# Two plain jobs in place of three at the start of each layer's up projection

## The chip, the cores and the metric

One core of one Trainium2 chip. The time is device microseconds of one execution; the kernel before took 2035.41 us, median of 3 runs (2034.48 to 2036.59).

## The reference

A two-layer encoder trunk on two batches of 512 tokens with width 1024, float32. The change touches only the up projection of the gated MLP behind each layer's mixer:

```python
def conv_gated_ffn(h, w_up, conv_w, conv_b, w_down):
    a = h @ w_up                      # 1024 x 5632
    a = conv_general_dilated(a, conv_w, padding 1, width 3, depthwise) + conv_b
    gate, val = jnp.split(a, 2, axis=-1)
    return (jax.nn.silu(gate) * val) @ w_down

def trunk(x, ...):                    # for both batches
    for i in range(2):
        x = x + mixer_i(rmsnorm(x, ...))
        x = x + conv_gated_ffn(rmsnorm(x, ffn_norm_g[i]), ...)
```

## The kernel before

**Precision.** Every product of float32 matrices is made as three fast matmuls: each operand is split into a high part (fp32r, made by ACT with a Copy) and the low rest (value minus high, made by DVE at L1460, "lo"), and PE adds high x high, high x low, low x high (`triple`, L795 to L797). Weights go in as the stationary 128x128 tile, activations as 512 columns.

**Jobs.** The up projection has 22 jobs a layer (`NUP`), one for each 128 gate columns and the 128 value columns that belong to them. With both batches, a job is a 2x2 block product: weight quarters A11, A12, A21, A22 (rows: gate or value columns; columns: lower or upper half of the 1024 inputs), activation quarters (halves of the inputs by batch). The first `PLAIN` jobs are plain: four entries A11 to A22, each 24 matmuls (2 batches x 4 tiles x 3), 96 in all. Each uses the activations before the norm factor, and `scaled(j, half)` (L1701) multiplies the four finished PSUM banks by the factor of each token, two banks at a time. The other jobs (`NWIN`) are done with seven products P1, P2, P6, P5, P7, P3, P4 of 12 matmuls each, 84 in all. For these the activations must exist as normed sums of quarters, each 128x2048, high and low: P1 and P2 are normed quarters themselves (`norm`, then `norm_lo(k)` in eight pieces of 512), P5, P6, P7, P4 are differences that POOL makes (L2043, L2046, L2047, L2050), P3 a quarter again; `part(o, ...)` splits them (L1236 on ACT, lo on DVE). They are made once a layer while the plain jobs run. For each such job POOL also makes four 128x512 sums of the weights, S1, S2, S4, S3 (`s_sum`, L2035); S1 is the weight of P5, S2 of P6, S4 of P3, S3 of P7. S2 needs S1, S4 needs S2.

**Order.** Every engine has its queue written out by hand; engines meet only by semaphores. `hi(n)` (ACT, L1192) and `w_lo(n)` (DVE) split the weight of entry n into a ring of 4 places; place n is free when product n-4 is done, and PE's entry n waits for `w_lo(n)`. `first_jobs` holds the order on ACT and DVE while the plain jobs run, `up_job(j)` that of each seven-product job, with a branch for `j == PLAIN`, the first of them. PE's `product` waits, in the first such job, for the activation parts (`b_lo`, `READY`: P1 4, P5 5, P2 9, P6 10, P3 11, P7 12, P4 13 increments) and always for three copies that ACT makes of PSUM banks: P6 for `copy_t1` (L1201), P7 for `copy_u2` (L1206), P3 for `copy_p5` (L1212). `copy_t1` writes over the norm factors of batch 0, so in the first seven-product job it waits until all scalings are done.

**Behind a job.** `mid` (ACT, L1228), two `taps` (DVE, L1729 and L1732), `gate` (silu, ACT, L1233) and `gated_hidden` (DVE, L1738) turn its banks into the hidden rows, which SP stores. A later job's P1 and P2 wait for these. SP loads the weights of job j+2 into the buffer of job j when its last split is done, and two jobs behind the first seven-product job it loads x back (`j == PLAIN + 2`).

**POOL's order before**, a layer: the norm of one quarter (L2039), the differences for P5 (L2043), P6 (L2046), P7 (L2047), P4 (L2050), then S1, S2, S4, S3 of the first seven-product job, then the sums of each later job, each behind the split of the entry that used its place before.

Of the kernel before, what the change touches and what calls it, by code (L numbers as in the profile page):

```python
# [34 lines left out]
KD = D // P  # L35
# [43 lines left out]
OPENS = (True, True, False, True, False, False, False)  # L79
NOP = 7  # L80
NUP = FT
PLAIN = 3
NWIN = NUP - PLAIN
HALFK = 4

# [29 lines left out]
def build(nc, xT, w_qkv, w_o, w_in, w_out, w_up, w_down, wsT, bs, vec, dist, squares, yT):  # L115
    with ExitStack() as ctx:
# [858 lines left out]
        def _(act):  # L975
# [197 lines left out]
            def ffn(layer):  # L1173
# [57 lines left out]
                def gate(j, s):  # L1231
                    act.wait_ge(cv_done, (u0 + j) * 4 + 2 * s + 1)
                    A(bank[:, banks(j)[1 + s]], yg[:, s], ACT.Silu).then_inc(silu, 1)  # L1233
# [9 lines left out]
                def first_jobs():  # L1243

                    hi(2)
                    hi(3)
                    hi(4)
                    act.wait_ge(st_col, layer + 1)
                    A(rstd_col[:].rearrange("p s c -> p (s c)"), bank[:, 6, 0:NS * NT], ACT.Sqrt, scale=1.0 / D,
                      bias=eps[:, 0:1]).then_inc(st_root, 1)  # L1250
                    act.wait_ge(x_out, 16 * KD * (layer + 1))
                    act.wait_ge(xg_lo, KD + 32 * layer + 16)
                    for k in range(HALFK):
                        A(x[:, k, 1], x[:, k, 1], ACT.Copy, scale=col(G_FFN + layer * KD + k)).then_inc(b_gain, 1)
                    hi(5)
                    for s in range(NS):
                        act.wait_ge(st_row, layer * NS + s + 1)
                        A(rstd[:, s], bank[:, 5 - s], ACT.Copy).then_inc(st_copy, 1)
                    for k in range(KD):
                        act.wait_ge(b_norm, layer * 12 + k + 1)  # L1260
                        A(bh[(P1, P2)[k // HALFK]][:, k % HALFK], x[:, k, 0], ACT.Copy).then_inc(b_hi, 1)
                    hi(6)
                    mid(0, 0)
                    mid(0, 1)
                    mid(0, 2)
                    gate(0, 0)
                    hi(7)
                    mid(0, 3)
                    act.wait_ge(b_t, layer * 4 + 1)
                    part(P5, x[:, 0:HALFK, 0])  # L1270
                    gate(0, 1)
                    hi(8)
                    mid(1, 0)
                    hi(9)
                    gate(1, 0)
                    hi(10)
                    mid(1, 1)
                    mid(1, 2)
                    hi(11)
                    gate(1, 1)  # L1280
                    mid(1, 3)
                    hi(12)
                    hi(13)
                    act.wait_ge(prod, w0 + POS[PLAIN - 1, A21] + 1)
                    act.wait_ge(b_t, layer * 4 + 2)
                    part(P6, x[:, 0:HALFK, 0])
                    hi(14)
                    act.wait_ge(b_norm, layer * 12 + 12)
                    part(P3, x[:, HALFK:KD, 1])
                    mid(2, 0)  # L1290
                    act.wait_ge(prod, w0 + POS[PLAIN - 1, A22] + 1)
                    act.wait_ge(b_t, layer * 4 + 3)
                    part(P7, x[:, 0:HALFK, 1])
# [159 lines left out]
        def _(dve):  # L1453
# [211 lines left out]
            def ffn(layer):  # L1665
# [17 lines left out]
                def part(o, src, n):  # L1683

                    dve.wait_ge(b_hi, layer * NB + n)
                    lo(bl[o][:], src, bh[o][:]).then_inc(b_lo, 1)
# [58 lines left out]
                def first_jobs():  # L1745

                    w_lo(2)
                    w_lo(3)
                    w_lo(4)
                    dve.wait_ge(st_root, layer + 1)  # L1750
                    V.reciprocal(rstd_col[:], rstd_col[:]).then_inc(st_rec, 1)
                    dve.wait_ge(st_rec, layer + 1)
                    for s in range(NS):
                        V.tensor_tensor(mem["dg"][:, s], ident[:].unsqueeze(1).to_broadcast([P, NT, P]),
                                        rstd_col[:, s].unsqueeze(2).to_broadcast([P, NT, P]), ALU.mult) \
                            .then_inc(st_diag, 1)
                    w_lo(5)
                    dve.wait_ge(st_copy, layer * NS + 1)
                    dve.wait_ge(x_out, 16 * KD * (layer + 1))
                    for k in range(KD):  # L1760
                        norm(k, 0, bank[:, 5])
                    dve.wait_ge(st_copy, (layer + 1) * NS)
                    for k in range(HALFK, KD):
                        norm(k, 1, bank[:, 4])
                    scaled(0, 0)
                    w_lo(6)
                    for k in range(HALFK):
                        norm_lo(k)
                    scaled(0, 1)
                    taps(0, 0)  # L1770
                    taps(0, 1)
                    w_lo(7)
                    taps(0, 2)
                    part(P5, x[:, 0:HALFK, 0], 9)
                    gated_hidden(0, 1)
                    taps(0, 3)
                    gated_hidden(0, 0)
                    w_lo(8)
                    scaled(1, 0)
                    for k in range(HALFK, KD):  # L1780
                        norm_lo(k)
                    w_lo(9)
                    taps(1, 0)
                    w_lo(10)
                    scaled(1, 1)
                    taps(1, 1)
                    w_lo(11)
                    taps(1, 2)
                    gated_hidden(1, 1)
                    taps(1, 3)  # L1790
                    w_lo(12)
                    gated_hidden(1, 0)
                    w_lo(13)
                    part(P6, x[:, 0:HALFK, 0], 10)
                    scaled(2, 0)
                    w_lo(14)
                    part(P3, x[:, HALFK:KD, 1], 11)
                    scaled(2, 1)
                    taps(2, 0)
                    w_lo(15)  # L1800
                    taps(2, 1)
                    part(P7, x[:, 0:HALFK, 1], 12)

                def up_job(j):
# [195 lines left out]
        def _(pool):  # L2000
# [18 lines left out]
            def ffn(layer):  # L2019
# [24 lines left out]
                pool.wait_ge(b_norm, layer * 12 + 12)  # L2044
                pool.wait_ge(b_lo, layer * NB + READY[P5])
                G.tensor_tensor(x[:, 0:HALFK, 0], x[:, HALFK:KD, 1], x[:, 0:HALFK, 0], ALU.subtract).then_inc(b_t, 1)  # L2046
                G.tensor_tensor(x[:, 0:HALFK, 1], x[:, HALFK:KD, 1], x[:, 0:HALFK, 1], ALU.subtract).then_inc(b_t, 1)  # L2047
                pool.wait_ge(b_t, layer * 4 + 2)
                pool.wait_ge(b_lo, layer * NB + READY[P2])
                G.tensor_tensor(x[:, HALFK:KD, 0], x[:, HALFK:KD, 0], x[:, 0:HALFK, 0], ALU.subtract).then_inc(b_t, 1)  # L2050
                for kind in (S1, S2, S4, S3):
                    s_sum(PLAIN, kind, None)


# [79 lines left out]
```

## Time and profile before

| | |
|---|---|
| median of 3 runs | 2035.41 us |
| profiled execution | 2035.61 us, span 2033.8 us, mean granted clock 0.998 |
| PE | busy 2003.8 us (99%), 9316 matmuls |
| DVE | 1245.3 us (61%) |
| ACT | 942.6 us (46%) |
| POOL | 340.8 us (17%) |
| DMA | 97 GB/s mean |

Busy time of PE counts each matmul from its start to its end, and these overlap; the distance of starts in the timeline is what a matmul costs. The span runs from the first to the last instruction, the execution's own time a little beyond both ends. A timeline row has start and duration in us, engine, line, operation, output and inputs with their sizes; "[1.11 <-DVE spl L1460]" is idle time of the engine before the instruction and what ended it. For a row with xN, the duration goes from the first start to the last end.

### The profile page before, as it was taken

The page shows a single profiled execution, that of the slowest core. Times are in us where ns is not written, and L with a number is a line of the kernel's source. Part 1 is how long each engine was busy: PE and PEld are TensorE (multiplying, and loading weights), DVE is VectorE, ACT ScalarE, POOL GpSimd, SP SyncE. Part 2 cuts the span into 40 slices and gives each one's busy share as a digit, 9 for nine tenths or more (in the row PEclk, how much of TensorE's full clock was granted, in tenths as well). Part 3 has the DMA queues.
Part 4 walks back from the last instruction along what each step waited for, and adds up shares of the span by engine and source line. Part 5 has one row for each costly group of instructions (what it writes and reads, how often), then busy time and mean ns, then how long its engine had stood idle before and what let it go on. Part 6 is the DMA issues. An engine that isn't in the chain of part 4 may idle for free.

```text
span 2033.8 us, 24674 instructions
## 1 busy us (share of the span) xinstructions
PE 2003.8 (99%) x9316; PEld 1652.9 (81%) x9316; DVE 1245.3 (61%) x1687; ACT 942.6 (46%) x1445; POOL 340.8 (17%) x238
## 2 busy tenths in 40 slices
PE   8999899999999999999999999999999999999999
PEld 8988567887888888888888888788788888888887
DVE  5288785588777777634536244549877777753433
ACT  6243697645554555423424522334554554542221
POOL 0022100352222222000102000215323223200000
PEclk9999999999999999999999999999999999999999
DMA  5111000412433232444443211141252232244444
GB/s 174 32 42 31 28 17 9 147 53 87 157 88 94 68 89 73 150 150 140 146 160 109 78 42 32 52 145 48 77 176 80 77 93 81 77 156 151 144 141 175
DMA packets 193646, 196.50 MB, mean 97 GB/s; under 512 B 32768, under 2 KB 147968, under 8 KB 193536
## 3 DMA queue, kind: packets, MB, share of 16 engines
q1 hardware_dynamic: 193392, 194.81, 30.7%
q8 instruction: 71, 1.16, 0.2%
q14 instruction: 39, 0.32, 0.1%
q10 hardware_dynamic: 144, 0.21, 0.0%
HBM read 159.33 MB, written 35.65 MB: 96 GB/s over the span
## 4 chain that ended last, share of the span: by engine, by line
PE 82%; issue 12%; DVE 4%; ACT 2%; POOL 0%; POOLq 0%; ACTq 0%; DVEq 0%
PE bank L795 21%; PE bank L796 21%; PE bank L797 21%; PE bank L551 4%; PE bank L553 4%; PE bank L552 4%; PE bank L653 1%; PE bank L655 1%; PE bank L654 1%; PE bank L736 1%; DVE bl L1460 1%; PE bank L717 1%; PE bank L933 1%; PE bank L704 1%; DVE spl L1460 0%
## 5 line engine op out<-in xcount | busy, mean ns | idle before, releaser
L795 PE MATMUL bank<-bh,spl 128*128 128x512 f32 x1064 | 415.1, 390 | 4.5 <-DVE spl L1460 4.3
L796 PE MATMUL bank<-bl,spl 128*128 128x512 f32 x1064 | 414.1, 389 | 0.0
L797 PE MATMUL bank<-bh,spl 128*128 128x512 f32 x1064 | 414.0, 389 | 0.0
L795 PE MATMUL bank<-hid_h,down_h 128*128 128x512 f32 x704 | 273.9, 389 | 0.0
L796 PE MATMUL bank<-hid_l,down_h 128*128 128x512 f32 x704 | 273.9, 389 | 0.0
L797 PE MATMUL bank<-hid_h,down_l 128*128 128x512 f32 x704 | 273.9, 389 | 0.0
L1460 DVE TENSOR_TENSOR hid_l<-hid_w,hid_h 128x1024 fp32r<-128x1024 f32 x88 | 107.8, 1225 | 269.4 <-ACT hid_h L1343 269.4
L795 PEld LDWEIGHTS bank<-bh,spl 128*128 128x128 f32 x1064 | 199.7, 188 | 50.5 <-issue 7.4
L797 PEld LDWEIGHTS bank<-bh,spl 128*128 128x128 f32 x1064 | 199.7, 188 | 41.7
L796 PEld LDWEIGHTS bank<-bl,spl 128*128 128x128 f32 x1064 | 199.7, 188 | 41.1
L1343 ACT ACTIVATE hid_h<-hid_w 128x1024 fp32r<-128x1024 f32 x88 | 93.2, 1059 | 297.7 <-DMA down_w<-w_down 297.7
L1460 DVE TENSOR_TENSOR spl<-raw,spl 128x512 fp32r<-128x512 f32 x138 | 107.4, 780 | 127.8 <-ACT spl L1192 127.8
L2035 POOL TENSOR_TENSOR sums<-raw 128x512 f32<-128x512 f32 x76 | 100.0, 1316 | 405.8 <-DVE spl L1460 396.3
L797 PEld LDWEIGHTS bank<-hid_h,down_l 128*128 128x128 f32 x704 | 132.2, 188 | 27.4
L795 PEld LDWEIGHTS bank<-hid_h,down_h 128*128 128x128 f32 x704 | 132.2, 188 | 27.4
L796 PEld LDWEIGHTS bank<-hid_l,down_h 128*128 128x128 f32 x704 | 132.2, 188 | 27.3
L1460 DVE TENSOR_TENSOR spl<-sums,spl 128x512 fp32r<-128x512 f32 x152 | 105.1, 691 | 59.6 <-ACT spl L1192 59.6
L1192 ACT ACTIVATE spl<-sums 128x512 fp32r<-128x512 f32 x152 | 95.7, 630 | 92.4 <-PE bank L797 92.4
L1233 ACT ACTIVATE bank<-gate_out 128x512 f32<-128x512 f32 x88 | 52.7, 599 | 117.2 <-DVE gate_out L1732 117.2
L551 PE MATMUL bank<-act2h,mwh 128*128 128x512 f32 x224 | 88.2, 394 | 1.7 <-DVE act2l L1460 1.5
L1192 ACT ACTIVATE spl<-raw 128x512 fp32r<-128x512 f32 x138 | 85.1, 621 | 8.9 <-DMA raw<-w_up 4.7
L552 PE MATMUL bank<-act2l,mwh 128*128 128x512 f32 x224 | 87.2, 389 | 0.0
(217 smaller groups left out, 3765.3 us busy)
## 6 DMA issues: line engine op xcount, KB each, us to landing
raw<-w_up SPq DMA_DIRECT2D x88, 512.0 KB, 5.3
hid_w<-hidden_kept SPq DMA_DIRECT2D x88, 512.0 KB, 3.5
hidden_kept<-hidden SPq DMA_DIRECT2D x88, 256.0 KB, 2.3
down_w<-w_down SPq DMA_DIRECT2D x88, 256.0 KB, 3.8
x_kept<-x SPq DMA_DIRECT2D x16, 512.0 KB, 6.9
x<-x_kept SPq DMA_DIRECT2D x16, 512.0 KB, 8.5
gws<-w_in SPq DMA_DIRECT2D x32, 256.0 KB, 3.1
qws<-w_qkv SPq DMA_DIRECT2D x24, 256.0 KB, 3.8
```

The source lines that it names most:

```text
L551: mm(out, wh, ah, start=first, stop=False)
L552: mm(out, wh, al, start=False, stop=False)
L553: return mm(out, wl, ah, start=False, stop=last)
L653: mm(o, xh, gwh[:, sl % 4], start=(k == 0), stop=False)
L795: mm(out, wh, ah, start=first, stop=False, skip_group_check=True)
L796: mm(out, wh, al, start=False, stop=False, skip_group_check=True)
L797: return mm(out, wl, ah, start=False, stop=last, skip_group_check=True)
L1192: A(mem["spl"][n % RING][:, 0], src, ACT.Copy).then_inc(sp_hi, 1)
L1233: A(bank[:, banks(j)[1 + s]], yg[:, s], ACT.Silu).then_inc(silu, 1)
L1343: A(m["hh"][:], m["hw"][:], ACT.Copy).then_inc(d_hi, 1)
L1460: return V.tensor_tensor(out, whole, f(high), ALU.subtract)
L2035: G.tensor_tensor(out, a, b, op).then_inc(w_sum, 1)
```

## The change

`PLAIN` goes from 3 to 2, so that 2 plain and 20 seven-product jobs stand where 3 and 19 stood, and the entries of the jobs behind are numbered anew. In `first_jobs` of ACT and DVE the evictions of one plain job go, and the splits of the activation parts, which stood among those of job 2, now stand among those of job 1. POOL's S1 and S2 of the first seven-product job go from behind the last difference to between the differences for P6 and P7.

```diff
@@ -79,7 +79,7 @@
 OPENS = (True, True, False, True, False, False, False)
 NOP = 7
 NUP = FT
-PLAIN = 3
+PLAIN = 2
 NWIN = NUP - PLAIN
 HALFK = 4
 
@@ -1270,24 +1270,14 @@
                     part(P5, x[:, 0:HALFK, 0])
                     gate(0, 1)
                     hi(8)
-                    mid(1, 0)
                     hi(9)
-                    gate(1, 0)
-                    hi(10)
-                    mid(1, 1)
-                    mid(1, 2)
-                    hi(11)
-                    gate(1, 1)
-                    mid(1, 3)
-                    hi(12)
-                    hi(13)
                     act.wait_ge(prod, w0 + POS[PLAIN - 1, A21] + 1)
                     act.wait_ge(b_t, layer * 4 + 2)
                     part(P6, x[:, 0:HALFK, 0])
-                    hi(14)
+                    hi(10)
                     act.wait_ge(b_norm, layer * 12 + 12)
                     part(P3, x[:, HALFK:KD, 1])
-                    mid(2, 0)
+                    mid(1, 0)
                     act.wait_ge(prod, w0 + POS[PLAIN - 1, A22] + 1)
                     act.wait_ge(b_t, layer * 4 + 3)
                     part(P7, x[:, 0:HALFK, 1])
@@ -1780,25 +1770,13 @@
                     for k in range(HALFK, KD):
                         norm_lo(k)
                     w_lo(9)
+                    part(P6, x[:, 0:HALFK, 0], 10)
+                    w_lo(10)
+                    part(P3, x[:, HALFK:KD, 1], 11)
+                    scaled(1, 1)
                     taps(1, 0)
-                    w_lo(10)
-                    scaled(1, 1)
+                    w_lo(11)
                     taps(1, 1)
-                    w_lo(11)
-                    taps(1, 2)
-                    gated_hidden(1, 1)
-                    taps(1, 3)
-                    w_lo(12)
-                    gated_hidden(1, 0)
-                    w_lo(13)
-                    part(P6, x[:, 0:HALFK, 0], 10)
-                    scaled(2, 0)
-                    w_lo(14)
-                    part(P3, x[:, HALFK:KD, 1], 11)
-                    scaled(2, 1)
-                    taps(2, 0)
-                    w_lo(15)
-                    taps(2, 1)
                     part(P7, x[:, 0:HALFK, 1], 12)
 
                 def up_job(j):
@@ -2044,11 +2022,13 @@
                 pool.wait_ge(b_norm, layer * 12 + 12)
                 pool.wait_ge(b_lo, layer * NB + READY[P5])
                 G.tensor_tensor(x[:, 0:HALFK, 0], x[:, HALFK:KD, 1], x[:, 0:HALFK, 0], ALU.subtract).then_inc(b_t, 1)
+                for kind in (S1, S2):
+                    s_sum(PLAIN, kind, None)
                 G.tensor_tensor(x[:, 0:HALFK, 1], x[:, HALFK:KD, 1], x[:, 0:HALFK, 1], ALU.subtract).then_inc(b_t, 1)
                 pool.wait_ge(b_t, layer * 4 + 2)
                 pool.wait_ge(b_lo, layer * NB + READY[P2])
                 G.tensor_tensor(x[:, HALFK:KD, 0], x[:, HALFK:KD, 0], x[:, 0:HALFK, 0], ALU.subtract).then_inc(b_t, 1)
-                for kind in (S1, S2, S4, S3):
+                for kind in (S4, S3):
                     s_sum(PLAIN, kind, None)
```

## Rows read from the trace of the kernel before

**Rows 1.** Windows: stretch, its us, each engine's busy us (count), PEclk, DMA.

```profile
447.50:469.20 21.70, 21.70 (x97) 17.99 (x96) 18.15 (x22) 9.99 (x13) 10.92 (x5) 1.00 0.23 68
469.20:490.80 21.60, 19.83 (x85) 15.47 (x85) 20.51 (x25) 12.31 (x17) 7.15 (x4) 1.00 0.06 18
```

**Rows 2.** Timeline of PE: start, duration, line, operands, [idle before].

```profile
447.50 0.39 PE L795 MATMUL bank<-act2h,spl 128*128 128x512 f32 x1
...
469.26 0.39 PE L795 MATMUL bank<-bh,spl 128*128 128x512 f32 x1
...
474.70 0.39 PE L795 MATMUL bank<-bh,spl 128*128 128x512 f32 x1
...
490.81 0.47 PE L795 MATMUL bank<-bh,spl 128*128 128x512 f32 x1 [1.11 <-DVE spl L1460]
```

**Rows 3.** Timeline of DVE, layer 0, 397 to 490 us.

```profile
397.62 0.75 DVE L1476 SCALAR_TENSOR_TENSOR act2l<-x,vectors,act2h 128x512 fp32r<-128x512 f32 x1 [0.43 <-ACT act2h L1158]
...
439.10 2.55 DVE L1460 TENSOR_TENSOR spl<-raw,spl 128x512 fp32r<-128x512 f32 x1
...
441.58 1.29 DVE L1701 TENSOR_TENSOR bank<-bank,rstd 128x512 f32<-128x512 f32 x2
...
442.77 5.72 DVE L1460 TENSOR_TENSOR bl<-x,bh 128x512 fp32r<-128x512 f32 x4
...
448.41 0.68 DVE L1460 TENSOR_TENSOR spl<-raw,spl 128x512 fp32r<-128x512 f32 x1
...
465.97 2.29 DVE L1460 TENSOR_TENSOR bl<-x,bh 128x2048 fp32r<-128x2048 f32 x1 [1.26 <-ACT bh L1236]
...
472.18 1.29 DVE L1701 TENSOR_TENSOR bank<-bank,rstd 128x512 f32<-128x512 f32 x2
...
473.38 0.74 DVE L1729 SCALAR_TENSOR_TENSOR gate_out<-bank,vectors,gate_out 128x511 f32<-128x511 f32 x1
...
474.83 0.68 DVE L1460 TENSOR_TENSOR spl<-sums,spl 128x512 fp32r<-128x512 f32 x1
...
485.37 1.18 DVE L1460 TENSOR_TENSOR spl<-raw,spl 128x512 fp32r<-128x512 f32 x1
...
489.97 0.69 DVE L1460 TENSOR_TENSOR spl<-raw,spl 128x512 fp32r<-128x512 f32 x1 [0.18 <-ACT spl L1192]
```

**Rows 4.** Timeline of POOL, layer 0, 436 to 457 us.

```profile
436.49 4.61 POOL L2046 TENSOR_TENSOR x<-x 128x2048 f32<-128x2048 f32 x1 [4.74 <-DVE bl L1460]
...
441.07 5.07 POOL L2047 TENSOR_TENSOR x<-x 128x2048 f32<-128x2048 f32 x1
...
448.63 4.94 POOL L2050 TENSOR_TENSOR x<-x 128x2048 f32<-128x2048 f32 x1 [2.50 <-DVE bl L1460]
...
453.53 1.74 POOL L2035 TENSOR_TENSOR sums<-raw 128x512 f32<-128x512 f32 x1
...
455.35 1.30 POOL L2035 TENSOR_TENSOR sums<-sums,raw 128x512 f32<-128x512 f32 x1
```

**Rows 5.** Timeline of ACT, layer 0, 464 to 474 us.

```profile
464.02 1.92 ACT L1236 ACTIVATE bh<-x 128x2048 fp32r<-128x2048 f32 x1 [1.64 <-PE bank L797]
...
473.57 0.60 ACT L1201 ACTIVATE rstd<-bank 128x512 f32<-128x512 f32 x1 [1.55 <-DVE bank L1701]
```

**Rows 6.** Timeline of DVE, end of layer 0's down projection.

```profile
1075.20 1.41 DVE L1476 SCALAR_TENSOR_TENSOR act2l<-x,vectors,act2h 128x512 fp32r<-128x512 f32 x1
1076.53 1.78 DVE L1476 SCALAR_TENSOR_TENSOR act2l<-x,vectors,act2h 128x512 fp32r<-128x512 f32 x1
```

**Rows 7.** Timeline of POOL in the same stretch.

```profile
1076.20 1.56 POOL L2009 TENSOR_TENSOR sumsq<-sumsq,gate_out 128x512 f32<-128x512 f32 x1
```

**Rows 8.** Windows of PE alone, attention stage, around its longest idle time.

```profile
233.00:235.50 2.50, 0.00 (x0) 0.51 0.00 0
235.50:239.50 4.00, 3.87 (x17) 0.50 0.00 0
239.50:244.00 4.50, 4.50 (x34) 0.96 0.00 0
```

## The prediction

> **What bounds the kernel now.** I read the page's busy shares first: PE 99% busy, DVE 61%, ACT 46%, POOL 17%, so a matmul taken away counts in full unless PE then waits. Next the timeline of PE where the up projections begin. Matmuls start every 0.227 us: from 469.26 (P1 of the first seven-product job) to 474.70 (P6) are 24 of them, 5.44 us [rows 2]. Their 0.39 us durations overlap, and the price is the pitch. Then the windows of two stretches: while the last plain job runs (447.5 to 469.2) PE has no idle time; in the first seven-product job DVE is busy 20.5 of 21.6 us and PE only 19.8 [rows 1]. There PE waits for DVE: P1 of the next job starts at 490.81, marked as released by DVE's split [rows 2]. Without stalls it would start at 469.26 + 84 x 0.2267 = 488.30, so this layer loses 2.5 us at the change from plain jobs to seven products. Layer 1 repeats the whole stretch 956.0 us later, stall for stall. Last the timelines of DVE, POOL and ACT there, since the change cuts 21.76 us of PE time from the front of DVE's and POOL's preparation.
>
> **What goes.** A plain job is 96 matmuls, a seven-product one 84. 12 x 0.2267 = 2.72 us a layer, 5.4 us in all, on the path in full. The jobs stay 22, so mids, taps, gates, weight transfers and stores keep their number; a layer gets three weight splits more on ACT and DVE, three copies on ACT and four sums on POOL, and one addition less. From the fifth job on these lie beside full PE rows as for every seven-product job, cost 0. SP's order is the same by job: the transfer for job 3 stands behind the store of job 0, a whole job ahead of its need; x comes back one job earlier, at the same distance from the plain jobs. Both cost 0 too; were the weights late, each us late would be one of PE.
>
> **What sets the new stretch.** Job 1 ends at 447.50 as before [rows 2]; the edits act only behind it, except for S1 and S2 on POOL. The seven-product job needs, in PE's order: P2 needs the last of norm_lo(4 to 7) and w_lo(9); P6 needs copy_t1, which waits for scaled(1,1), and w_lo(10). In DVE's new order scaled(1,1) stands behind w_lo(9), part(P6), w_lo(10) and part(P3). Before, DVE waited 1.26 us before part(P6) at 465.97 because ACT had to wait for PE [rows 3, 5]: it was ahead of PE. Now it comes to that place from w_lo(9), which even before started at 448.41, behind job 1's end at 447.50.
>
> The second ingredient is the exclusion of POOL and DVE. A lo of DVE (two operands in SBUF) that takes 0.68 alone took 2.55 at 439.10, until the POOL subtraction of 436.49 + 4.61 = 441.10 was over; four at 442.77 took 5.72 around the next one [rows 3, 4]. When POOL has the next instruction ready and DVE waits, DVE gets in first: 441.07 took 5.07, 0.5 of them waiting, and 453.53 took 1.74 against 1.30 [rows 4]. When DVE has two in a row and POOL waits, POOL gets in between: POOL asked at 1076.20 during DVE's operation, took 1.56 (1.30 and 0.26 waiting), and DVE's next at 1076.53 took 1.78 against 0.75 for the same operation alone [rows 3, 6, 7]; four such turns follow one another there. So with both busy they alternate, one instruction each. The operations on PSUM (scaled 1.29 for two, taps) aren't held up [rows 3].
>
> The Trainium skill ("SBUF — State Buffer", Who interferes with whom) says that a DVE instruction with two SBUF inputs and a GpSimd instruction that reads SBUF exclude each other, and that the order of issue decides who blocks. The rows agree on the exclusion. Who is next when both wait it leaves to that order; read as first asked, first served, it gives the alternation and the same sum, while a DVE that kept the pair over its queue gives the second case below.
>
> **The sum, layer 0.** Prices: lo of 512 0.60 (pitch; 0.68 recorded), lo of 2048 2.20, two taps 1.45 (473.38 to 474.83), scaled 1.29 [rows 3]; POOL's sums 1.30, its subtractions 5.07 - 0.5 = 4.5 [rows 4].
> Up to P2: POOL's subtraction ends 441.1; w_lo(8) to 441.7; S1 to 442.8; norm_lo(4) to 443.4; S2 to 444.7; norm_lo(5) to 445.3; the subtraction for P7 (L2047) to 449.8; norm_lo(6) and (7), with POOL waiting for the second, to 451.0; w_lo(9) starts 451.0. PE starts 0.84 behind a split's start (489.97 to 490.81 [rows 2, 3]): P2 at 451.85 in place of 447.50 + 2.72 = 450.22. Stall 1.6.
> Up to P6: the subtraction for P4 (L2050) asks 0.22 after w_lo(9)'s start, as at 448.63 against 448.41 [rows 3, 4], and gets in at 451.6, to 456.1; part(P6) to 458.3; S4 to 459.6; w_lo(10) to 460.2; S3 to 461.5; part(P3) to 463.7; scaled(1,1) to 465.1; ACT's copy_t1 0.1 later, 0.60 long (473.57 behind 472.18 + 1.29 [rows 3, 5]), to 465.8. P2 ended at 454.6. Stall 11.2. ACT's own parts (1.92 [rows 5]) lie beside this.
> Clock: PE idle that long has a price of its own. In the attention stage the granted clock fell to 0.50 (1.2 of 2.4 GHz) inside PE's longest idle time, stayed there from 233.0, and went on at 0.50 after matmuls resumed: 3.87 busy us in the window to 239.5 and, as the next has 0.96 over 4.5 us, another 0.36, some 4.2 us [rows 8]. At half speed 4.2 us lose 2.1: P6 and P5 take 7.5, to 473.3.
> The end: DVE goes on with taps(1,0) to 466.5, w_lo(11) to 467.1, taps(1,1) (its mid waits in ACT's queue behind a gate) 467.9 to 469.3, part(P7) to 471.5, w_lo(12) (ACT's half stands behind copy_u2, which needs P6) 471.9 to 472.5, in time for P7 at 473.3; taps to 473.9, w_lo(13) 474.5, part(P4) 476.7, c22 477.3, w_lo(14) held by the next job's sum until 478.6. P4 starts at 478.75 and ends 481.5. From the corresponding split's end (485.37 + 1.18) to the next job's P1 (490.81) were 4.26 [rows 2, 3]: P1 at 482.9. Stall 1.4.
> Against 447.50 + 19.04 = 466.54 that is 16.4 us lost, where before 2.5 were lost: 13.8 more. Less the 2.72 saved: 11.1 us a layer, 22.3 in all. What follows P1 is as before, with the same small stalls.
>
> Bounds. P6 can't start before DVE has done part(P6), w_lo(10), part(P3), scaled(1,1) behind w_lo(9): even with w_lo(9) at 448.41 and POOL away that is 449.0 + 2.2 + 0.6 + 2.2 + 1.3 + 0.7 = 456.0, 3.1 late, 0.4 more than is saved. The upper end: POOL's other sums also get in, 1.3 us each, two a layer, and the clock stays half for a whole job (19 us: 9.5 lost, of which the later stalls hide 2): not near a row, so only part of it is in the range. I take the value by alternation, since rows 6 and 7 are the same two engines in the same state.
>
> On the clock, the Trainium skill ("TensorE: Matmul & The Clock Gate", Why this matters for your kernels) warns of idle gaps of PE between bursts: the array falls back to the half clock. The trace agrees (0.50 in rows 8). Taken as a full charge it would give 2 x 2.1 = 4.2 us; without any, the sum would be 21.5. In mine 1.7 of the 2.1 a layer is not a cost beside the rest, as DVE would release P7 at about 472.3 and P1 at 482.5 anyway, so the clock is worth 0.4 a layer.
>
> **Own time and median.** The profiled execution took 2035.61 for a span of 2033.8; + 22.3 = 2057.9. The median of the three runs is 0.2 lower: 2057.7 us.
>
> **The rivals.**
> DVE keeps the pair over its whole queue (0.13). Then norm_lo(4 to 7), w_lo(9) and part(P6) run through to 448.1, S2 to 449.4, L2047 to 453.9, w_lo(10) and part(P3) to 456.7, scaled(1,1) to 458.0, P6 at 458.8: stall 5.9, no stall at P2. P5 ends at 466.3 with the half clock, P1 of the next job is at 475.7, 9.2 late: 9.2 - 2.5 - 2.7 = 4.0 a layer, 2043.4 us. For it: 442.77 shows four los as one run behind POOL's instruction. Against: POOL had nothing to ask then, and rows 6 and 7.
> The clock decides (0.05). If it stays half beyond the 4.2 us, or falls again at a later stall, P7 to P4 are late too: 2 x 2 to 4 us more, 2062 to 2066.
> Faster (0.03): DVE's preparation fits into job 1 and the saving stands. Its place is copy_t1; it decides if scaled(1,1) ends before 452.2, 13 us before my sum. Then 2035.4 - 5.4 = 2030.0, and part of the 2.5 us of old stalls might go. For it: DVE sheds a job's evictions in this stretch (18.2 busy in rows 1). Against: the bound above, 456.0.
> No change (0.03): the best DVE order just cancels the gain, 0.4 a layer worse: 2036.2. It needs POOL's L2047 and L2050 not to hold DVE, against rows 3 and 4.
>
> **How the numbers follow.** Alternation has 0.76: 2057.7, own range 2053 to 2062. A measurement of this kernel tells about 0.2%, 4.1 us, from no change. Faster by more 0.03, within it 0.03, slower by more 0.94. The 8-in-10 range takes in the first rival's 2043 at its lower end and my own range above: 2042 to 2062.
>
> **What would show it.** Right: PE idle 11 us before the first P6, released by ACT's rstd copy (L1201), twice; 1.6 before P2; the clock at 0.5 from some 2 us into the gap until 4 us after it; DVE's part(P6) recorded with some 6.7 us (451.6 to 458.3), starting behind w_lo(9); a POOL instruction between every two los. P1 to P1 of the jobs after still 19.04. Wrong: the gap under 7 us with DVE's splits in an unbroken row (first rival); any stall of PE on a weight transfer; or P6 at 452.9 without a stall, which would overthrow the reading of DVE's queue.

## The result, and the profile after

The changed kernel takes 2056.02 us, median of 4 runs (2054.59 to 2057.37), against 2036.0 us for the kernel before (4 runs, 2034.48 to 2037.28): ratio 1.0101, 95% interval 1.0088 to 1.0113, some 20 us slower. The forecast was 2057.7, that is 22.3 over the 2035.41 that it started from; the kernel before read 0.6 higher here, so the change itself was forecast 2.3 too large, and the time only 1.7. The profiled execution took 2054.59 us, 19.0 more than the one of before.

The shares first. The page of the changed kernel: span, busy time by engine, and the chain that ended last.

```profile
span 2052.4 us, 24682 instructions
...
PE 2000.8 (97%) x9292; PEld 1649.9 (80%) x9292; DVE 1260.5 (61%) x1691; ACT 950.3 (46%) x1457; POOL 355.6 (17%) x246
...
PE 78%; issue 12%; DVE 7%; ACT 2%; POOL 0%; POOLq 0%; ACTq 0%; DVEq 0%
```

The last line is the chain of work that ended last, by engine: DVE's share of it is 7%, where it was 4% before. PE has 24 matmuls fewer and is 3.0 us less busy, in a span that is 18.6 us longer: the time is idle time of PE. POOL's busy time went up by 14.8 us and DVE's by 15.2. Part of that isn't work: the recorded duration of an instruction holds the time in which it is kept out.

The two windows that answer to [rows 1], the last plain job and the first seven-product job:

```profile
424.90:446.60 21.70, 21.70 (x97) 17.97 (x96) 20.66 (x22) 12.81 (x14) 15.57 (x5) 1.00 0.26 74
446.60:480.60 34.00, 21.43 (x85) 16.55 (x84) 32.92 (x28) 12.38 (x17) 19.11 (x8) 0.85 0.02 8
```

The plain job is full still. The seven-product job took 34.0 us in place of 21.6, with DVE (the third busy time) busy for 32.9 of them.

PE's timeline, layer 0, the instructions that it waited for, answering to [rows 2]: P2 and P6 of the first seven-product job, P1 of the next.

```profile
450.63 0.47 PE L795 MATMUL bank<-bh,spl 128*128 128x512 f32 x1 [1.15 <-DVE spl L1450]
463.95 0.80 PE L795 MATMUL bank<-bh,spl 128*128 128x512 f32 x1 [10.32 <-ACT rstd L1201]
480.63 0.47 PE L795 MATMUL bank<-bh,spl 128*128 128x512 f32 x1 [1.12 <-DVE spl L1450]
```

Layer 1 has the same three, some 965.7 us later; its P6:

```profile
1429.67 0.80 PE L795 MATMUL bank<-bh,spl 128*128 128x512 f32 x1 [10.32 <-ACT rstd L1201]
```

The first up-projection matmul of layer 0 stands at 399.47 here and at 400.38 before, so the forecast's times are to be read 0.91 us earlier. From that matmul to P1 of the second seven-product job are 81.16 us. Before, the same point (a job later, less the 19.04 of that job) is 490.81 - 400.38 - 19.04 = 71.39. The loss is 9.8 us a layer, 19.5 in all: it is all but 0.5 of the 20.

DVE in the gap, answering to [rows 3]: here lie the 10.3 us.

```profile
440.67 1.28 DVE L1691 TENSOR_TENSOR bank<-bank,rstd 128x512 f32<-128x512 f32 x2
441.87 8.01 DVE L1450 TENSOR_TENSOR bl<-x,bh 128x512 fp32r<-128x512 f32 x4
449.80 0.68 DVE L1450 TENSOR_TENSOR spl<-raw,spl 128x512 fp32r<-128x512 f32 x1
450.41 6.67 DVE L1450 TENSOR_TENSOR bl<-x,bh 128x2048 fp32r<-128x2048 f32 x1
457.00 1.74 DVE L1450 TENSOR_TENSOR spl<-sums,spl 128x512 fp32r<-128x512 f32 x1
458.66 3.34 DVE L1450 TENSOR_TENSOR bl<-x,bh 128x2048 fp32r<-128x2048 f32 x1
461.93 1.28 DVE L1691 TENSOR_TENSOR bank<-bank,rstd 128x512 f32<-128x512 f32 x2
```

POOL beside it, answering to [rows 4], and ACT's copy_t1, answering to [rows 5]:

```profile
440.16 1.74 POOL L2013 TENSOR_TENSOR sums<-raw 128x512 f32<-128x512 f32 x1
441.98 1.72 POOL L2013 TENSOR_TENSOR sums<-sums,raw 128x512 f32<-128x512 f32 x1
443.67 5.06 POOL L2027 TENSOR_TENSOR x<-x 128x2048 f32<-128x2048 f32 x1
450.02 4.90 POOL L2030 TENSOR_TENSOR x<-x 128x2048 f32<-128x2048 f32 x1 [1.30 <-DVE bl L1450]
454.88 3.31 POOL L2013 TENSOR_TENSOR sums<-raw,sums 128x512 f32<-128x512 f32 x1
458.15 1.70 POOL L2013 TENSOR_TENSOR sums<-raw 128x512 f32<-128x512 f32 x1
```

```profile
463.31 0.60 ACT L1201 ACTIVATE rstd<-bank 128x512 f32<-128x512 f32 x1 [12.05 <-DVE bank L1691]
```

Read the ends. DVE's part(P6) starts at 450.41 and ends at 457.08, while POOL's subtraction runs from 450.02 to 454.92: 2.2 of the 6.67 are its own work. The sum that starts at 454.88 lasts until 458.19, across all of part(P6)'s own work, and 1.1 of its own: it had asked and had to wait. w_lo(10) at 457.00 then waits for that sum, and part(P3) at 458.66 for the next. Whenever both have one ready, they take turns.

Last the clock, windows of PE alone (busy us, count, granted clock), answering to [rows 8]:

```profile
454.00:456.00 2.00, 0.00 (x0) 1.00 0.00 0
456.00:458.00 2.00, 0.00 (x0) 0.78 0.00 0
458.00:464.00 6.00, 0.04 (x1) 0.50 0.00 0
464.00:467.00 3.00, 3.00 (x7) 0.50 0.00 0
467.00:468.00 1.00, 1.00 (x5) 0.83 0.00 0
```

PE's last matmul before the gap ended at 453.6, and the clock was at 1.2 of 2.4 GHz from some 457.1 on (0.78 is the mean of 1.1 us at full and 0.9 at half). Matmuls stood 0.43 apart from 463.95 to 467.45, 3.5 us, then 0.227 again.

### The profile page after: what moved, and what is told of

The parts are those of the page before. It is cut to its first block, busy times and chain, and to the rows that moved or that the text cites. A ratio compares the mean times of both kernels' runs of the same rounds, so it can differ in the third digit from the quotient of the medians.

```text
span 2052.4 us, 24682 instructions
## 1 busy us (share of the span) xinstructions
PE 2000.8 (97%) x9292; PEld 1649.9 (80%) x9292; DVE 1260.5 (61%) x1691; ACT 950.3 (46%) x1457; POOL 355.6 (17%) x246
## 3 DMA queue, kind: packets, MB, share of 16 engines
q8 instruction: 70, 1.15, 0.2%
## 4 chain that ended last, share of the span: by engine, by line
PE 78%; issue 12%; DVE 7%; ACT 2%; POOL 0%; POOLq 0%; ACTq 0%; DVEq 0%
PE bank L795 20%; PE bank L797 20%; PE bank L796 20%; PE bank L551 4%; PE bank L552 4%; PE bank L553 4%; DVE bl L1450 2%; PE bank L653 1%; PE bank L654 1%; PE bank L655 1%; PE bank L736 1%; DVE spl L1450 1%; DVE x L1670 1%; PE bank L717 1%; PE bank L933 1%
## 5 line engine op out<-in xcount | busy, mean ns | idle before, releaser
L795 PE MATMUL bank<-bh,spl 128*128 128x512 f32 x1120 | 438.7, 392 | 26.2 <-ACT rstd L1201 20.6
L796 PE MATMUL bank<-bl,spl 128*128 128x512 f32 x1120 | 437.3, 390 | 0.0
L797 PE MATMUL bank<-bh,spl 128*128 128x512 f32 x1120 | 437.0, 390 | 0.0
L795 PEld LDWEIGHTS bank<-bh,spl 128*128 128x128 f32 x1120 | 211.0, 188 | 75.0 <-ACT rstd L1201 22.4
L797 PEld LDWEIGHTS bank<-bh,spl 128*128 128x128 f32 x1120 | 211.1, 188 | 43.9
L796 PEld LDWEIGHTS bank<-bl,spl 128*128 128x128 f32 x1120 | 211.1, 189 | 43.7
L1450 DVE TENSOR_TENSOR spl<-raw,spl 128x512 fp32r<-128x512 f32 x136 | 101.0, 745 | 132.1 <-ACT spl L1192 132.1
L2013 POOL TENSOR_TENSOR sums<-raw 128x512 f32<-128x512 f32 x80 | 105.0, 1312 | 407.1 <-DVE spl L1450 407.1
L1450 DVE TENSOR_TENSOR spl<-sums,spl 128x512 fp32r<-128x512 f32 x160 | 112.7, 704 | 63.3 <-ACT spl L1192 63.2
L1192 ACT ACTIVATE spl<-sums 128x512 fp32r<-128x512 f32 x160 | 100.8, 630 | 98.8 <-PE bank L797 97.9
L1233 ACT ACTIVATE bank<-gate_out 128x512 f32<-128x512 f32 x88 | 52.6, 598 | 99.6 <-DVE gate_out L1722 99.6
```

What stands on the lines that cost most here:

```text
L795: mm(out, wh, ah, start=first, stop=False, skip_group_check=True)
L796: mm(out, wh, al, start=False, stop=False, skip_group_check=True)
L797: return mm(out, wl, ah, start=False, stop=last, skip_group_check=True)
L1192: A(mem["spl"][n % RING][:, 0], src, ACT.Copy).then_inc(sp_hi, 1)
L1450: return V.tensor_tensor(out, whole, f(high), ALU.subtract)
L2013: G.tensor_tensor(out, a, b, op).then_inc(w_sum, 1)
```

## The experiments

The theory: DVE's remaining work in front of copy_t1, plus one POOL instruction for each of DVE's, comes to 10.3 us more than PE has work for. The rivals: the moved sums alone; copy_t1's place alone; the half clock. Medians, each with the kernel before timed on the same chip:

```
                              median   before    ratio [95%]
after                        2056.02  2036.00   1.0101 [1.0088, 1.0113]
e1_sums_last                 2056.78  2035.25   1.0103 [1.0086, 1.0120]
e2_three_plain_sums_moved    2035.86  2035.25   1.0002 [0.9992, 1.0012]
e3_scaling_first             2052.97  2035.25   1.0086 [1.0069, 1.0103]
e4_two_differences_tiny      2038.00  2035.25   1.0013 [1.0003, 1.0022]
e5_busy_filler               2055.35  2035.66   1.0097 [1.0081, 1.0113]
e6_sums_early_only           2049.94  2035.95   1.0067 [1.0052, 1.0083]
v1_pool_early                2037.73  2035.66   1.0012 [1.0003, 1.0022]
v2_pool_early_all_sums       2039.83  2035.66   1.0020 [1.0010, 1.0029]
v3_splits_before_p4_difference 2034.01  2035.32   0.9993 [0.9984, 1.0002]
v3_with_changed_pool_order   2053.52  2035.32   1.0089 [1.0074, 1.0105]
v4_copy_t1_earlier           2033.84  2035.95   0.9990 [0.9980, 0.9999]
```

**The change without its second half: all four sums last.**

```diff
-                for kind in (S1, S2):
-                    s_sum(PLAIN, kind, None)
                 G.tensor_tensor(x[:, 0:HALFK, 1], ... )   # P7
...
-                for kind in (S4, S3):
+                for kind in (S1, S2, S4, S3):
```

> The changed kernel with POOL's order of before: S1 and S2 again behind the last difference. Theory (DVE's splits and POOL's instructions alternate, and all of them together stand ahead of scaled(1,1)): the two sums are late instead of early, so the stall before the first P2 (1.15 us after the change) goes, but w_lo(10) now waits for them and the first P6 starts at about the same time as after the change (464 us, gap before it some 12 us). Time 2056, within 1.5 of the changed kernel. Rival (the new place of S1 and S2 makes the loss): P2 and P6 come back to where the plain order had them, and the time is near 2036 or below.

Measured 2056.78, as expected. PE's timeline:

```profile
466.06 0.79 PE L795 MATMUL bank<-bh,spl 128*128 128x512 f32 x1 [12.17 <-ACT rstd L1201]
```

DVE's w_lo(10):

```profile
459.63 1.20 DVE L1450 TENSOR_TENSOR spl<-sums,spl 128x512 fp32r<-128x512 f32 x1 [3.16 <-ACT spl L1192]
```

The stall at P2 is gone, and the one at P6 is longer by 1.9: the sums are paid for at one place or the other. Here DVE isn't only kept out: it stands idle for 3.16 us before w_lo(10), whose weight S2 is now made behind the difference for P4, and only then comes ACT's high part. The idle time before the first P6 is the price of the second plain job, not of the moved sums.

**The second half alone: the kernel before, with S1 and S2 moved.**

```diff
+                for kind in (S1, S2):
+                    s_sum(PLAIN, kind, None)
                 G.tensor_tensor(x[:, 0:HALFK, 1], ... )   # P7
...
-                for kind in (S1, S2, S4, S3):
+                for kind in (S4, S3):
```

> The kernel before, with three plain jobs, and only S1 and S2 moved between the differences for P6 and P7. Theory: with a plain job more in front, all that is delayed by 2 to 3 us at 441 to 451 us is caught up before DVE's part(P6), which waits for ACT and PE at 466: 2035.5, within 1.5 of the kernel before. Rival (the moved sums cost by themselves): some us a layer, 2038 to 2042.

Measured 2035.86, no difference. With a third plain job behind it, the same pair of sums costs nothing.

**Is it the place of copy_t1?** `scaled(1, 1)` right behind w_lo(9), so that copy_t1 waits for no part.

```diff
                     w_lo(9)
+                    scaled(1, 1)
                     part(P6, x[:, 0:HALFK, 0], 10)
...
                     part(P3, x[:, HALFK:KD, 1], 11)
-                    scaled(1, 1)
                     taps(1, 0)
```

> The changed kernel with scaled(1,1) directly behind w_lo(9) on DVE, ahead of the splits for P6 and P3. Theory (the total of DVE and POOL work ahead is the bound, the place of copy_t1 only shows it): P6 starts some 5 us earlier, near 459, now released by the split w_lo(10); then P5 and P7 wait for their splits, and the next job's P1 comes only 1 to 2 us a layer earlier: 2052 to 2054. Rival (the order of DVE's queue alone makes the stall): the whole stall before P6 shrinks and stays so, 10 us less a layer would be 2036 or below.

Measured 2052.97. PE's timeline, P6, P7 and P1 of the next job, then windows of PE:

```profile
459.33 0.76 PE L795 MATMUL bank<-bh,spl 128*128 128x512 f32 x1 [5.25 <-DVE spl L1450]
469.75 0.47 PE L795 MATMUL bank<-bh,spl 128*128 128x512 f32 x1 [2.10 <-DVE spl L1450]
...
479.80 0.47 PE L795 MATMUL bank<-bh,spl 128*128 128x512 f32 x1 [1.09 <-DVE spl L1450]
```

```profile
459.30:464.00 4.70, 4.67 (x11) 0.50 0.00 0
464.00:469.00 5.00, 3.65 (x14) 0.94 0.00 0
```

The gap at P6 is halved, a new one opens at P7, and the next job's P1 is only 1.3 us earlier (79.88 behind the layer's first matmul, which is at 399.92 here, against 81.16). Taking away the wait that the trace names gave back 2.6 us by that distance, twice (2.3 by the medians with each kernel's own before, 3.1 without), of 20: copy_t1 stood at the end of a queue that was late as a whole.

**Is it POOL's long instructions?** The differences for P7 and P4 cut to 8 columns; this kernel leaves the rest of these two parts out.

```diff
-                G.tensor_tensor(x[:, 0:HALFK, 1], x[:, HALFK:KD, 1], x[:, 0:HALFK, 1], ALU.subtract)...
+                G.tensor_tensor(x[:, 0, 1, 0:8], x[:, HALFK, 1, 0:8], x[:, 0, 1, 0:8], ALU.subtract)...
...
-                G.tensor_tensor(x[:, HALFK:KD, 0], x[:, HALFK:KD, 0], x[:, 0:HALFK, 0], ALU.subtract)...
+                G.tensor_tensor(x[:, HALFK, 0, 0:8], x[:, HALFK, 0, 0:8], x[:, 0, 0, 0:8], ALU.subtract)...
```

> The changed kernel with POOL's differences for P7 and P4 reduced to 8 columns each of one tile (the rest of these two activation parts is left out of the computation). It takes 9 us of POOL from the stretch; DVE's, ACT's and PE's instructions stay. Theory (POOL's instructions hold DVE's splits off): no stall before P2, P6 at about 456, some 3.4 us late and without a long half clock; next P1 8 to 9 us a layer earlier than after the change: about 2038.5 (2036 to 2041). Rival (DVE's own queue is too long, POOL only fills its gaps): 1 to 3 us a layer less, 2050 to 2054.

Measured 2038.00: some 17.5 of the 20 us are gone (17.3 to 18.0 by the medians, 17.6 by the distances below). DVE's timeline: norm_lo(4 to 7), w_lo(9), part(P6), w_lo(10), part(P3), of which the first took 8.01 and part(P6) 6.67; and PE's P6:

```profile
443.00 3.60 DVE L1450 TENSOR_TENSOR bl<-x,bh 128x512 fp32r<-128x512 f32 x4
446.52 0.68 DVE L1450 TENSOR_TENSOR spl<-raw,spl 128x512 fp32r<-128x512 f32 x1
447.12 2.28 DVE L1450 TENSOR_TENSOR bl<-x,bh 128x2048 fp32r<-128x2048 f32 x1
449.33 1.78 DVE L1450 TENSOR_TENSOR spl<-sums,spl 128x512 fp32r<-128x512 f32 x1
451.04 3.37 DVE L1450 TENSOR_TENSOR bl<-x,bh 128x2048 fp32r<-128x2048 f32 x1
```

```profile
456.36 0.50 PE L795 MATMUL bank<-bh,spl 128*128 128x512 f32 x1 [3.03 <-ACT rstd L1201]
```

Two times 4.4 us fewer of POOL's hold bring P6 8.7 us forward (it stands 55.75 behind the layer's first matmul, at 400.61 here, against 64.48). That is the mechanism, shown in size. PE stays idle for 3.0 us even so. That is near the bound of the prediction, P6 3.1 us late with POOL away, but POOL isn't away here: three sums still hold DVE by 1.1 each (3.60 where four splits at 0.60 take 2.5, 1.78 for 0.68, 3.37 for 2.28).

**What does the half clock cost?** 44 further matmuls of finished tiles into P6's bank, ahead of P6's own, keep PE at work in the gap.

```diff
+                if o == P6 and j == PLAIN:
+                    for _ in range(44):
+                        mm(bank[:, c], m["bh"][P1][:, 0, 0:P], m["bh"][P1][:, 0], start=True, stop=True)
```

> The changed kernel with 44 extra matmuls a layer (44 x 0.227 = 10.0 us) put into PE's idle time between P2 and P6 of the first seven-product job, into a bank that P5 opens anew afterwards, so that PE doesn't idle and the result is the same. Theory (the half clock is absorbed, since DVE would release P7 and the next P1 hardly earlier): the granted clock stays at 1.00, P6 and P5 run at 0.227 us a matmul in place of 0.427 and end 1.6 us earlier, P7 then waits for its split, and the next P1 comes at most 0.2 us earlier: 2055.5 to 2056.5, same as the changed kernel. Rival (the clock is paid in full): 1.6 us a layer less, 2052.8.

Measured 2055.35, 0.15 below the band. Windows of all engines: the clock is the number behind POOL's time.

```profile
446.00:458.00 12.00, 10.83 (x48) 8.67 (x48) 12.00 (x5) 3.42 (x4) 10.71 (x3) 1.00 0.00 0
458.00:470.00 12.00, 11.47 (x50) 8.85 (x48) 11.16 (x11) 5.67 (x8) 3.39 (x3) 1.00 0.00 0
```

PE's timeline, P7 and P1 of the next job:

```profile
470.74 0.47 PE L795 MATMUL bank<-bh,spl 128*128 128x512 f32 x1 [0.81 <-DVE spl L1453]
...
480.78 0.47 PE L795 MATMUL bank<-bh,spl 128*128 128x512 f32 x1 [1.10 <-DVE spl L1453]
```

At full clock throughout, the next job's P1 is where it was (81.17 behind the first matmul, against 81.16): PE gets through P6 and P5 sooner and waits for DVE at P7. The 1.7 us that the half clock took from P6 and P5 are absorbed here. The medians differ by 0.7, within what they vary; the distances differ by 0.01.

**What are the sums worth?** After, with the four sums right behind the norm, S1 some 20 us earlier, DVE's and ACT's order untouched.

```diff
                                 ALU.mult).then_inc(b_norm12, 1)
+                for kind in (S1, S2, S4, S3):
+                    s_sum(PLAIN, kind, None)
```

> The changed kernel with one edit: POOL makes all four sums of the first seven-product job directly behind the norm of the quarter (420 us), the differences keep their order; DVE and ACT as changed. Theory (each POOL instruction among DVE's splits costs a turn of 1.1 us): four turns leave the stretch, P2 has no stall, the first P6 comes 4 to 4.5 us earlier and so does the next job's P1: 2047 (2046 to 2049). Rival (a small sum costs nothing, only the 4.5 us differences hold DVE): 2054 or more.

Measured 2049.94, 6 us back, between theory and rival: 3 off the theory's value and 0.9 above its band. DVE's, PE's and POOL's timelines:

```profile
457.71 0.68 DVE L1450 TENSOR_TENSOR spl<-sums,spl 128x512 fp32r<-128x512 f32 x1
458.31 2.28 DVE L1450 TENSOR_TENSOR bl<-x,bh 128x2048 fp32r<-128x2048 f32 x1
```

```profile
462.54 0.80 PE L795 MATMUL bank<-bh,spl 128*128 128x512 f32 x1 [8.21 <-ACT rstd L1201]
```

```profile
429.24 4.63 POOL L2023 TENSOR_TENSOR x<-x 128x2048 f32<-128x2048 f32 x1 [2.50 <-DVE bl L1450]
```

w_lo(10) takes 0.68 in place of 1.74 and part(P3) 2.28 in place of 3.34: a sum's turn costs DVE 1.06, and four of them 4.2 us a layer. 3.0 came back. The sums now hold DVE at its earlier splits, norm_lo(0 to 3), on which the difference for P5 (L2023) waits; it starts 28.23 behind the layer's first matmul in place of 26.76: 1.5 us later, and with it the chain of differences.

**The distances.** From the layer's first up-projection matmul to P1 of the second seven-product job, layer 0, and twice the difference to the 71.39 of before, beside the measured difference of medians:

```
        distance   2 x (distance - 71.39)   measured
after      81.16            19.5              20.0
sums last  81.64            20.5              21.5
scaling    79.88            17.0              17.7
tiny       72.34             1.9               2.7
filler     81.17            19.6              19.7
sums early 78.19            13.6              14.0
```

One stretch of 80 us, twice, accounts for every one of these kernels to within 1.1 us.

**Can two plain jobs be made to pay?** These set POOL's work ahead. First: three sums behind the norm, the difference for P7 ahead of that for P6, the one for P4 behind w_lo(9), and DVE's and ACT's orders to match (P7 ready as the 11th, P3 as the 12th).

```diff
+                for kind in (S1, S2, S4):
+                    s_sum(PLAIN, kind, None)
...
+                G.tensor_tensor(x[:, 0:HALFK, 1], ... )   # P7, ahead of P6
                 G.tensor_tensor(x[:, 0:HALFK, 0], ... )   # P6
```

> A version after the theory, with two plain jobs: POOL's instructions lie where DVE works on PSUM or waits. S1, S2, S4 right behind the norm of the quarter (DVE still makes PSUM products there), the difference for P7 in POOL's idle time ahead of the one for P6, the one for P4 behind w_lo(9) beside scaled and taps, S3 behind w_lo(10), the next job's sums behind the split of P4; DVE and ACT in the order of PE's needs. Theory: P6 at most 2 to 3 us late, losses of the layer 3.5 to 5 us against 15 after the change and 2.5 before, so 1 us better to 0.5 worse a layer than the kernel before: 2031 to 2036. Rival (the place of POOL's work doesn't matter, only the sum of DVE and POOL): 2045 or more.

Measured 2037.73, 1.7 above the band. PE's stalls; the last of them once more as it is in layer 1; and windows of PE around both:

```profile
455.39 0.47 PE L795 MATMUL bank<-bh,spl 128*128 128x512 f32 x1 [2.00 <-DVE spl L1451]
470.37 0.47 PE L795 MATMUL bank<-bh,spl 128*128 128x512 f32 x1 [1.13 <-DVE spl L1451]
475.51 0.58 PE L795 MATMUL bank<-bh,spl 128*128 128x512 f32 x1 [2.18 <-DVE spl L1451]
...
1432.88 0.47 PE L795 MATMUL bank<-bh,spl 128*128 128x512 f32 x1 [2.17 <-DVE spl L1451]
```

```profile
473.00:475.50 2.50, 0.34 (x2) 1.00 0.86 235
475.50:479.00 3.50, 3.49 (x9) 0.53 0.76 208
...
1432.80:1436.30 3.50, 3.41 (x14) 1.00 0.70 195
```

The 10.3 us gap is gone, and three of 1 to 2 us stand in its place, 5.3 in all against 2.1 before. Here the half clock isn't free: from P1 of the second seven-product job to P1 of the third are 23.16 us in layer 0, where the clock fell to 0.53, and 21.91 in layer 1, where it stayed at 1.00 behind the same stall. Of the 11 executions eight took 2036.9 to 2037.9 at a mean clock of 0.997 and three 2040.0 to 2040.5 at 0.995; in what places the clock fell in those three no trace shows. The second also moves S3 there:

> The same with S3 too in the early place, behind S4. Theory: it holds DVE's splits off there by 1.3 us, which are made up before job 1 ends, and takes one alternation out of the critical stretch: 0 to 1.2 us a layer less than with S3 behind w_lo(10): 2030 to 2035.

Measured 2039.83, missed by more: the first stall grew to 3.04, with a fourth sum ahead of the chain of differences. The third puts part(P6), w_lo(10) and the next job's first splits ahead of what isn't urgent, and the difference for P4 behind w_lo(10):

```diff
-                pool.wait_ge(b_lo, layer * NB + READY[P2])
+                pool.wait_ge(b_lo, layer * NB + READY[P6])
                 G.tensor_tensor(x[:, HALFK:KD, 0], ... )  # P4
```

> The version with POOL's work early, further worked out from its trace: all four sums early, the difference for P4 only behind the split for P6 (so that w_lo(9), part(P6) and w_lo(10) run unheld and PE finds P6 ready), its 4.5 us then under scaled and taps; the weight splits of the next job's P1 and P2 ahead of the last taps, and that job's sums behind them. Theory: stalls of a layer to its fourth seven-product P1 of 2.5 to 4 us in place of 6 to 7, 2.7 us less of matmuls: 2029 to 2033, the first version faster than the kernel before. Rival (DVE's total of instructions in the stretch is the bound, and earlier is only taken from later): as v1, 2036 to 2039.

Measured 2034.01, ratio 0.9993 (0.9984 to 1.0002): no difference that can be told, and just above its band. Its stalls are 3.3 us a layer, 1.2 more than before, which by this count would leave 1.5 of the 2.72 saved. Beside it ran the same DVE and ACT orders with POOL's order of the changed kernel:

> The same orders on DVE and ACT, with POOL's order of the changed kernel (S1, S2 between the differences for P6 and P7, then P4's, S4, S3). Theory (POOL's place counts as much as DVE's): P2 2 us late, P6 4 us, P7 6 to 7 us late, together 8 to 10 us of stalls a layer: 2042 to 2048. Rival (DVE's order alone mends it): within 2 us of v3.

Measured 2053.52: 19.5 us slower than its twin, for POOL's order alone. The expectation was 5 to 11 too low. PE's P2 and P6, and POOL's difference for P6:

```profile
453.31 0.47 PE L795 MATMUL bank<-bh,spl 128*128 128x512 f32 x1 [2.97 <-DVE spl L1453]
463.37 0.79 PE L795 MATMUL bank<-bh,spl 128*128 128x512 f32 x1 [5.77 <-ACT rstd L1201]
```

```profile
438.69 4.94 POOL L2028 TENSOR_TENSOR x<-x 128x2048 f32<-128x2048 f32 x1 [6.97 <-DVE bl L1453]
```

That difference starts 38.35 behind the layer's first matmul, where it is 36.11 in the changed kernel: this DVE order does part(P5) later, on which it waits. I had counted only POOL's turns.

The last moves the copy_t1 that P6 of the second seven-product job waited 1.68 us for to an earlier place in ACT's queue:

> v3 with two moves on ACT behind the first seven-product job: the high part of the next P6's weight goes ahead of the gate, copy_t1 of the next job directly behind it. In v3's trace the next job's P6 waited 1.68 us for that copy in each layer. Theory: most of it goes, 1.2 to 1.6 us a layer: 2031.5 (2030.5 to 2032.5), 0.15 to 0.25% faster than the kernel before. Rival (DVE is late at once behind it): as v3, 2034.

Measured 2033.84, ratio 0.9990 (0.9980 to 0.9999), 1.3 above the band and nearer the rival's value. The stall moved on, in PE's timeline to P3:

```profile
485.97 0.50 PE L795 MATMUL bank<-bh,spl 128*128 128x512 f32 x1 [0.83 <-ACT sumsq L1212]
```

2.8 us of stalls a layer are left in place of 3.3. This is the fastest version with two plain jobs, by 0.1% over the kernel before, an interval that just leaves out 1: a tenth of what the change lost, and less than half of the 5.4 that it removes from PE.

For these versions the distance has to go further, from a layer's first up-projection matmul to P1 of the third seven-product job, as part of their stalls lies behind the second. Before, the same point (a job later, less 19.04) is 91.52 in layer 0 and 91.53 in layer 1:

```
                              layer 0  layer 1   both, less before   measured
three sums early               92.87    91.62           1.4             2.1
four sums early                92.73    94.50           4.2             4.2
splits before P4's difference  90.37    90.60          -2.1            -1.3
the same, changed POOL order  100.26   100.47          17.7            18.2
copy_t1 earlier                90.04    90.21          -2.8            -2.1
```

## Why the prediction was right, step by step

**The saving**, 2.72 us a layer: right. 24 matmuls fewer, nothing else late behind the stretch; no wait of PE on a weight transfer.

**P2.** The stall was put at 1.6 us; P2 starts 450.63 - 449.32 = 1.3 late. S2 and the whole of the difference for P7 got in between the four norm splits, which took 8.01 for 5.72 [rows 3]. S1 ended at 441.90, beside scaled(1,0), and held no split itself; it only put S2 and the difference off.

**P6.** The forecast, moved by 0.91, is 464.9; it came at 463.95, with 10.6 us of stall for 11.2. Each link is in the rows: part(P6) 6.67 against "some 6.7", w_lo(10) and part(P3) each with a sum in front, then scaled(1,1), copy_t1, P6. The 0.95 us lie in the one term that was mis-sized: I charged DVE the recorded 1.30 of a sum [rows 4], and it is held for 1.06 (1.74 - 0.68, and 3.34 - 2.28). Three of the four turns up to P6 were charged so, 0.7 of the 0.95. The subtraction was charged with its time less POOL's own wait, 4.5, and the row shows 6.67 - 2.28 = 4.4. The Trainium skill ("GPSIMD Engine Reference", 3.1 Elementwise) gives some 2.6 cycles an element for an addition or subtraction of two tensors, and counts its cycles at 1.2 GHz. The estimate from it is 1.1 us for 512 columns and 4.4 for 2048, and the holds in the trace agree (1.06 and 4.4), while the recorded spans are 0.2 longer (1.30 and 4.6).

**Alternation**, the choice on which the sum hung: right. The second case, DVE keeping the pair over its queue, had P6 stall by 5.9 us and no stall at P2; the rows show 10.3 and 1.15. The Trainium skill ("SBUF — State Buffer", Who interferes with whom) has the order of issue decide who blocks; read as first asked, first served, the trace agrees in the turns that the rows show (the sum of 454.88 waits for part(P6), which had asked before it).

**The clock.** Half for 3.5 us of matmuls (forecast 4.2), counted as 0.4 us a layer of 2.1. It fell 3.5 us into the gap, where the forecast had some 2. The kernel with filler matmuls shows that it costs nothing that can be told here: right in kind, 0.4 too high.

**P1 of the next job** was put at 482.9 - 0.9 = 482.0 and came at 480.63: 0.95 from P6, 0.4 from the shorter half clock, by which ACT's split of entry 12 came sooner. The stall before it, 1.12 recorded and 1.4 forecast, ends a stretch in which DVE has no pause from w_lo(14) on, and w_lo(14) is held by the next job's sum for 0.5 us (1.18 for 0.68); how much of the stall that makes was not tried. So 9.8 us a layer in place of 11.1, 19.5 in place of 22.3, and the medians say 20.0.

What the forecast hadn't asked is whether the loss hangs on the orders rather than on there being two plain jobs: with POOL's work placed earlier, and DVE's and ACT's orders to match, the same 22 jobs run level with before. POOL's full reordering under DVE's unchanged order was not tried, only its sums (6.1 us back).

**The bound** is the step that was wrong, though the number didn't hang on it. P6 was to be 3.1 us late "even with w_lo(9) at 448.41 and POOL away". But 448.41 is the time of a w_lo(9) that POOL's difference for P7 had held back: the norm splits before it took 5.72 [rows 3]. With two tiny differences w_lo(9) starts 45.9 behind the layer's first matmul, 2.1 earlier than the bound's 48.0, and two sums behind it hold DVE for 2.2. The two cancel, so that P6 at 55.75 beside the bound's 55.6 is luck and no confirmation. Taking these 2.2 off, and the 1.1 of the sum before w_lo(9), puts P6 at some 52.5, where P2 ends (52.6). That is an estimate from these rows, which leaves ACT aside; no run has POOL's work wholly out of the stretch. By it DVE's order alone would allow a level result, and what rules it out is the place of POOL's work. The reordered versions, which change both engines' orders, don't tell how much of their gain is DVE's.

## What to carry to other kernels

Shortening the work of the critical engine also shortens the cover that it gives: before taking a job from in front of a preparation stage, add up the other engines' queues up to the first operand that is needed, with every instruction of an engine that excludes it (here POOL for DVE) in between. Do that sum over the whole queue, not for the instruction that the wait names: moving copy_t1's input ahead gave back 2.6 us of 20, shrinking what held DVE gave back 17.5. Where two engines alternate, place the slower one's long instructions where the faster has nothing of that kind to do.

## What the runs showed of the hardware that was not expected

- A POOL addition recorded with 1.30 us holds DVE for 1.06, its subtraction of 4.9 for 4.4: durations of the partner overstate the hold by some 0.2 to 0.5.
- After a restart at the half clock, full clock came back at different times: after 3.5 us of matmuls (after, idle 10.3), and after about 5.3 (scaling first, idle 5.25; 4.7 at 0.50 and 0.6 of the next window).
- The length of the idle time alone did not say whether the clock falls: 3.03 us idle left it at full (two tiny differences), and 2.18 us idle, with a stall of 1.13 five us earlier, let it fall to 0.53 for 3.5 us (three sums early). The same kernel's layer 1, with 2.17 idle behind a stall of 1.10 at the same place, stayed at 1.00. With four sums early it is the other way round: 3.04 idle in layer 0 left it at 1.00, and 3.10 in layer 1 was followed by 0.57 over 4 us. Where the difference lies was not tried.
